# Token-half norms with experts in three sizes, and the first attention's copies ahead of its exponentials

## The edit

**Experts in three sizes.** A third form, THREE, has 96 slots. Its first 64 slots are one stationary operand used on both column halves as in SPLIT; its last 32 slots are stationary on four column quarters, with 128 moving columns each for gate and up and 256 for down, into a part of the bank of their own and into bank 5. Positions 0 and 6 become THREE, with ranks 1 and 2; position 3 stays FULL, with rank 0. The routing table gets a ninth seat (position 0's overflow beyond its second run) and 14 rows for 13.

**Copies first.** ScalarE copies turn(p-2), then cturn, then runs exp(p). The copies of `nsa_value` go to VectorE, behind `nsa_max(p)`. On TensorE cturn stands behind turn(p-2) at even p, one step earlier than before.

```diff
-KIND = [FULL, SPLIT, SPLIT, FULL, SPLIT, SPLIT, FULL, SPLIT]
-BY_SIZE = [0, 3, 4, 1, 5, 6, 2, 7]
+KIND = [THREE, SPLIT, SPLIT, FULL, SPLIT, SPLIT, THREE, SPLIT]
+BY_SIZE = [1, 3, 4, 0, 5, 6, 2, 7]
+SLOTS = {FULL: P, THREE: HALF + QUARTER, SPLIT: HALF}
-EXTRA = 4
+SEATS = EXPERTS + 1
+SPARE = EXPERTS + SEATS
+EXTRA = 5
...
-        if p >= 3 and (p - 3) % 2 == 0:
-            out.append(("nsa_cturn", (p - 3) // 2))
         if 2 <= p <= HEADS + 1:
             out += [("nsa_turn", 2 * (p - 2)), ("nsa_turn", 2 * (p - 2) + 1)]
+            if p % 2 == 0:
+                out.append(("nsa_cturn", (p - 2) // 2))
...
+                                elif kind is THREE:
+                                    mm_plain(b[lo, 0:T], XG[:, k, lo], w[:, k * 512:k * 512 + T], first, last, None)
+                                    mm_plain(b[hi, 0:T], XG[:, k, lo], w[:, k * 512 + T:(k + 1) * 512], first, last, None)
...
+                            if kind is THREE:
+                                for k in range(KT):
+                                    for c in range(4):
+                                        at = k * 512 + c * P
+                                        mm_plain(b[quarters[c], T:T + P], XG[:, k, HALF:HALF + QUARTER], w[:, at:at + P], k == 0, k == KT - 1,
+                                                 ("moe_gu" if i else used) if k == KT - 1 and c == 3 else None)
...
-                        turns = 4 if kind is FULL else 2
+                        turns = {FULL: 4, THREE: 3, SPLIT: 2}[kind]
...
+                        if kind is THREE:
+                            for f in range(4):
+                                h = ht[:, 2 * P + f * QUARTER:2 * P + (f + 1) * QUARTER]
+                                for c in range(4):
+                                    at = f * D + c * T
+                                    mm_plain(s.psum[quarters[c], 5, 0:T], h, w[:, at:at + T], u == 0 and f == 0,
+                                             u == FEJ - 1 and f == 3, used_down if f == 3 and c == 3 else None)
...
+            nsa_exp(1)
+            for p in range(2, HEADS + 2):
+                nsa_turned(p - 2)
+                if p < HEADS:
+                    nsa_exp(p)
...
-                n = 512 if kind is FULL else T
+                n = {FULL: 512, THREE: T + P, SPLIT: T}[kind]
...
+                elif kind is THREE:
+                    for n in range(2):
+                        half = slice(n * HALF, (n + 1) * HALF)
+                        ins = f(YG[0:HALF, n * 512:(n + 1) * 512], s.psum[half, 4, :])
+                    ins.then_inc(s.sem("moe_y"), 1)
...
+            for p in range(2, HEADS + 3):
                 if p < HEADS:
                     nsa_max(p)
-                nsa_scale(p - 1)
+                if p >= 4:
+                    nsa_mix(p - 4)
+                if p <= HEADS:
+                    nsa_scale(p - 1)
+            nsa_mix(HEADS - 1)
...
+                if kind is THREE:
+                    c = MOE_BASE + 3 * FEJ - 1
+                    eng.wait_ge(s.sem(f"used{c % RING}"), upto(3, c // RING + 1))
+                    for i in range(4):
+                        ins = eng.tensor_copy(YG[HALF:HALF + QUARTER, i * T:(i + 1) * T],
+                                              s.psum[i * QUARTER:(i + 1) * QUARTER, 5, 0:T])
+                    ins.then_inc(s.sem("moe_y"), 1)
```

More of the change, by code:

```diff
@@ L53 @@
 FULL = "full"
+QUARTER = P // 4
 SPLIT = "split"
-KIND = [FULL, SPLIT, SPLIT, FULL, SPLIT, SPLIT, FULL, SPLIT]
-BY_SIZE = [0, 3, 4, 1, 5, 6, 2, 7]
-ROOM = [P if k is FULL else HALF for k in KIND]
+THREE = "three"
+KIND = [THREE, SPLIT, SPLIT, FULL, SPLIT, SPLIT, THREE, SPLIT]
+BY_SIZE = [1, 3, 4, 0, 5, 6, 2, 7]
+SLOTS = {FULL: P, THREE: HALF + QUARTER, SPLIT: HALF}
+ROOM = [SLOTS[k] for k in KIND]
 LOOP_AT = 3
-EXTRA = 4
+SEATS = EXPERTS + 1
+SPARE = EXPERTS + SEATS
+EXTRA = 5
 ROWS = EXPERTS + EXTRA + 1
@@ L325, in host_layout @@
     put("z_t", np.ascontiguousarray(z.T))
-    for n, row in (("iota", np.arange(EXPERTS)), ("by_size", BY_SIZE), ("room", ROOM),
-                   ("before", np.tril(np.ones((EXPERTS, EXPERTS)), -1).ravel()),
-                   ("split_by", [0 if k is FULL else HALF for k in KIND]),
+    for n, row in (("iota", np.arange(EXPERTS)), ("by_size", BY_SIZE + BY_SIZE[:1]), ("room", ROOM + [ROOM[0] + P]),
+                   ("before", np.tril(np.ones((SEATS, SEATS)), -1).ravel()),
+                   ("split_by", [HALF if k is SPLIT else 0 for k in KIND]),
                    ("late", np.arange(EXPERTS) > LOOP_AT), ("row_no", np.arange(ROWS))):
@@ L960, in _ @@
             lo, hi = slice(0, HALF), slice(HALF, P)
+            quarters = [slice(QUARTER * c, QUARTER * (c + 1)) for c in range(4)]
             def expert(x, base, kind):
@@ L1023, in expert @@
                                 mm_plain(s.psum[lo, 4, :], h, left, first, last, None)
-                                mm_plain(s.psum[hi, 4, :], h, right, first, last, used_down if f == 3 else None)
+                                mm_plain(s.psum[hi, 4, :], h, right, first, last, used_down if f == 3 and kind is SPLIT else None)
+                        if kind is THREE:
[5 more added lines that the diff above has]
+                                             u == FEJ - 1 and f == 3, used_down if f == 3 and c == 3 else None)
                 eng.wait_ge(s.sem("sel_t_ready"), upto(1, 1))
@@ L1029, in expert @@
                         if a == 0:
-                            eng.wait_ge(s.sem("moe_y"), upto(2, n + 1))
-                        if kind is FULL:
-                            mm_plain(s.psum[:, 2 * a + n, :], sel_t[:, a * P:(a + 1) * P],
-                                     YG[:, n * 512:(n + 1) * 512], True, True, "moe_out")
+                            eng.wait_ge(s.sem("moe_y"), upto(2, 2 if kind is THREE else n + 1))
+                        if kind is not SPLIT:
+                            rows = slice(0, SLOTS[kind])
+                            mm_plain(s.psum[:, 2 * a + n, :], sel_t[rows, a * P:(a + 1) * P],
+                                     YG[rows, n * 512:(n + 1) * 512], True, True, "moe_out")
                         else:
@@ L2197, in _, with nsa_mix @@
             eng.wait_ge(own.sem, own.value)
-            for p in range(2, HEADS + 1):
+            def nsa_mix(p):
+                eng.wait_ge(product_ready, made("nsa_value", p))
+                eng.tensor_copy(MIX[:, 8 + p // 2, p % 2 * P:(p % 2 + 1) * P],
+                                bank_of("nsa_value", p)[:, 0:P]).then_inc(own.frees("nsa_value", p), 1)
+            for p in range(2, HEADS + 3):
                 if p < HEADS:
                     nsa_max(p)
-                nsa_scale(p - 1)
+                if p >= 4:
[3 more added lines that the diff above has]
+            nsa_mix(HEADS - 1)
             norms_by_half(1, "about", 2, (0, 0), vec("g_mix_post", 0, 8), 0, 1, vec("g_ffn_pre", 0, 8))
```

79 lines of the change are left out of this document (38 added, 41 removed).

## What the kernel has to compute

```python
# first attention, per head
p_s = softmax(masked q k^T)          # selected branch; the window branch alike
o   = g0 * o_c + g1 * o_s + g2 * o_w # o_c: compressed keys, 15 of them

def moe_swiglu(h, router_w, wg, wu, wd):
    logits = (t @ router_w).astype(jnp.float32)
    top_v, top_i = lax.top_k(logits, TOP_K)          # TOP_K = 2
    gates = jax.nn.softmax(top_v, axis=-1)
    ...
    for e in range(N_EXPERTS):                       # 8, each 1024 -> 3584 -> 1024
        out = out + combine[:, e:e + 1] * swiglu(t, wg[e], wu[e], wd[e])
```

## Baseline

| | us |
|---|---|
| median of 3 runs | 2672.34 (2668.37 to 2673.58) |
| the profiled execution's own time | 2673.03 |
| its span in the trace | 2671.2 |
| TensorE busy | 2457.8 (92% of the span) |
| VectorE, ScalarE busy | 792.8, 390.2 |
| weight loads busy (beside the matmuls) | 1757.8 |
| mean granted clock of TensorE | 0.969 |
| DMA, mean over the span | 242 GB/s, 646 MB in all |

### Profiler output for the unedited kernel

One profiled execution on the slowest core, in us unless ns is written; L12 is line 12 of the kernel. 1 busy time (PEld: TensorE's weight loads), 2 busy tenths in 40 slices (PEclk: granted clock), 3 DMA queues, 4 the chain that ended last, 5 costly groups with the idle time before them and its releaser, 6 DMA issues.

```text
span 2671.2 us, 29241 instructions
## 1 busy us (share of the span) xinstructions
PE 2457.8 (92%) x12410; PEld 1757.8 (66%) x12410; DVE 792.8 (30%) x1606; ACT 390.2 (15%) x887; POOL 0.2 (0%) x4
## 2 busy tenths in 40 slices
PE   2989899999999998998999989799988999879997
PEld 2876599889899885477888766544544445434454
DVE  5574426633947621333111332300000000000002
ACT  1122521002021002332001110200000001000002
POOL 0000000000000000000000000000000000000000
PEclk9989999999899999999999989799999999999999
DMA  9554036763747762214534100497999989999884
GB/s 394 216 209 173 1 127 252 284 252 132 275 193 300 298 252 110 79 64 181 221 142 158 64 0 1 196 394 290 406 427 427 377 300 378 428 427 393 306 350 201
DMA packets 44907, 646.24 MB, mean 242 GB/s; under 512 B 4976, under 2 KB 4976, under 8 KB 5104
## 3 DMA queue, kind: packets, MB, share of 16 engines
q1 hardware_dynamic: 43776, 636.51, 60.0%
q10 hardware_dynamic: 1008, 7.92, 0.8%
HBM read 643.36 MB, written 1.05 MB: 241 GB/s over the span
## 4 chain that ended last, share of the span: by engine, by line
PE 81%; DMA 11%; DVE 5%; ACT 2%; issue 1%; ACTq 0%; SPq 0%; DVEq 0%
PE psum L765 55%; PE psum L1040 24%; DMA ring<-in_stream 10%; DVE arena L1790 2%; ACT arena L1407 1%; DVE mod_acc L1796 1%; PE psum L769 1%; DMA arena<-in_x_t 1%; ACT TMP L1407 1%; DVE TMP L2099 1%; PE psum L1003 0%; DVE TMP L1790 0%; DVE rstd L2028 0%; DVE arena L1796 0%; DVE TMP L1793 0%
## 5 line engine op out<-in xcount | busy, mean ns | idle before, releaser
L765 PE MATMUL psum<-arena,ring 128*128 128x256 f32 (+2 forms) x6144 | 1184.0, 357 | 18.6 <-ACT arena L1407 16.4
L765 PEld LDWEIGHTS psum<-arena,ring 128*128 128x128 f32 (+1 forms) x6144 | 1038.6, 193 | 150.5 <-issue 33.0
L1040 PE MATMUL psum<-ring,arena 128*64 128x256 f32 (+2 forms) x3808 | 814.5, 469 | 50.9 <-DMA ring<-in_stream 41.7
L1040 PEld LDWEIGHTS psum<-ring,arena 128*64 128x64 f32 (+1 forms) x3808 | 388.3, 151 | 447.2 <-issue 323.4
L1796 DVE SCALAR_TENSOR_TENSOR mod_acc<-ring,small,mod_acc 128x512 f32<-128x512 f32 x336 | 252.6, 752 | 11.9
L1790 DVE TENSOR_TENSOR TMP<-TMP,psum 128x256 f32<-128x256 f32 (+1 forms) x56 | 29.2, 521 | 710.1 <-ACT TMP L1407 710.1
L1407 ACT ACTIVATE arena<-psum 128x512 f32<-128x512 f32 (+5 forms) x220 | 100.6, 481 | 491.3 <-PE psum L765 319.8
L1407 ACT ACTIVATE TMP<-psum 128x512 f32<-128x512 f32 (+2 forms) x74 | 36.6, 496 | 922.8 <-PE psum L1040 718.4
L765 PE MATMUL psum<-consts_sb,mod_acc 128*128 128x1 f32 x384 | 51.0, 255 | 63.4 <-DVE mod_acc L1796 57.9
L765 PEld LDWEIGHTS psum<-consts_sb,mod_acc 128*128 128x128 f32 x384 | 53.9, 209 | 66.6 <-issue 52.1
L1790 DVE TENSOR_TENSOR arena<-TMP,psum 128x512 f32<-128x512 f32 x37 | 25.5, 688 | 196.1 <-PE psum L765 193.1
(11 more groups left out here) (167 smaller groups left out, 1001.8 us busy)
## 6 DMA issues: line engine op xcount, KB each, us to landing
ring<-in_stream SPq DMA_DIRECT2D x303, 2048.0 KB, 11.6
arena<-in_tables ACTq DMA_DIRECT2D x2, 1024.0 KB, 4.8
R<-in_tables ACTq DMA_DIRECT2D x1, 1536.0 KB, 6.3
consts_sb<-in_consts ACTq DMA_DIRECT2D x1, 1310.0 KB, 17.5
arena<-in_x_t ACTq DMA_DIRECT2D x1, 1024.0 KB, 24.4
arena<-in_ctx_t ACTq DMA_DIRECT2D x1, 1024.0 KB, 4.8
out_t<-arena SPq DMA_DIRECT2D x1, 1024.0 KB, 3.9
vecs_sb<-in_vecs ACTq DMA_DIRECT2D x1, 792.5 KB, 9.9
```

The source lines that it names most:

```text
L765: ins = eng.matmul(out, lhsT, rhs, start=start, stop=stop)
L1040: ins = eng.matmul(out, lhsT, rhs, start=start, stop=stop)
```

## A guess before measuring

FULL experts were taken as bound by TensorE, SPLIT by the DMA weight stream, the first attention as waiting for ScalarE's copy. 2673.0 - 66 (experts) - 9.7 (attention) + 0.8 (routing table) gave 2598 us, range 2584 to 2640.

## On the chip

The edit saved 2.8% of the run time.

The changed kernel takes 2596.09 us (median of 4 runs, 2594.78 to 2597.89) against 2671.71 before (4 runs): a ratio of 0.9717, 95% interval 0.9702 to 0.9732, 75.6 us less. Forecast were 2598 within 2584 to 2640. The profiled execution took 2596.1 us, its span 2594.3, 76.9 under the span before. The sum came out right by 2 us because its terms' errors cancelled: the experts gave 10.5 us less than forecast, the attention and the stretch behind it 6.5 and 5.2 us more.

What follows compares the result with a forecast made beforehand.

Steps and rivals of the forecast that it cites:

- TensorE's block: Experts at positions 0 and 6: a THREE block takes 16.6 us, 4.4 less than FULL, with four quarters running at once.
- three at a time: Rival for THREE's narrow products: quarters overlap three at a time or loads cost a third more; 2622 us, chance 0.12.
- a floor of 56 ns a pass: Rival for THREE's narrow passes: none is shorter than 56 ns, +3.7 us a block; 2654 us, chance 0.07.
- two at a time: Rival for THREE's narrow products: only two quarters overlap, a block of 21.8 us; 2675 us, chance 0.05.
- none at all: Rival, the other side: THREE's quarters do not overlap, a block of 32.2 us; 2821 us, chance 0.07 shared with overflow.
- the gain lies between 31 and 36.9; I take 33, twice: Groups at positions 0 and 6: saving between TensorE's own 31 us and the stream's whole loss of 36.9; together -66 us.
- I count the waits alone: First attention: TensorE's 10.7 us of waits for ScalarE's copy go, without clock recovery; -9.7 us with the start's +1.
- if the clock stayed at 2.4 GHz: First attention's loop: TensorE's own work would take 8.0 us a period of two steps, against 8.8 otherwise.
- ScalarE's circle: First attention's loop: turn(p-1) waits for exp(p), which stands behind turn(p-2)'s copies; 7.8 us over two steps, just under TensorE's.
- The +1 for the start: First attention's start: cturn ahead of scores(3) waits for VectorE's compressed weights; slip of 2.8 us, 1 reaching the loop.
- Routing table: Ahead of the first expert: the larger table's operations cost 0 to 0.8 us more, taken as +0.8.
- Counts, copies of THREE at the end: Experts: the token counts still give 8 runs; THREE's added copies before scattering, some 1.6 us, are covered by the gather.

Runs made afterwards that it cites:

- e4: The changed kernel with positions 0 and 6 in SPLIT form, their tokens beyond the 64th left out: 2587.19 us, 0.9688 of the kernel before.
- e3: The changed kernel with 16 passes of one quarter in a row (down: 8) instead of 2: 2745.23 us, 1.0276 of the kernel before.
- e12: The changed kernel with eight passes of one quarter in a row (down: 8) instead of 2: 2700.44 us, 1.0108 of the kernel before.
- e7: The changed kernel with both SPLIT parts of gate and up first, then both narrow parts: 2593.37 us, 0.9713 of the kernel before.
- e5: The changed kernel with ScalarE's copy of cturn behind the exponentials again: 2631.02 us, 0.9833 of the kernel before.
- e8: The changed kernel with eight extra ScalarE copies behind the last exponentials, TensorE waiting for them before the output product: 2604.33 us, 0.9751 of the kernel before.
- e6: The changed kernel with the value copies back on ScalarE: 2603.90 us, 0.9751 of the kernel before.

## Afterwards

### Why the prediction was right, and where not

**TensorE's block: right.** 16.90 us for 16.6. The narrow work and its changes of tiling took 5.9 for 5.6: passes of 30.5 and 60 ns for 27 and 54, which hold part of the changes, and changes of 0.15 us for 0.08. The Trainium skill's rule that a change of tiling drains TensorE ("TensorEngine Tiling (Array Packing)", Key Properties) has its price here: 0.15 us, far from the whole pass of 0.38 that the forecast weighed. The rivals fall by the same rows: three at a time (+1.75 us a block; +0.3 seen), a floor of 56 ns a pass (30.5 seen), two at a time, none at all. The last one's condition, an issue that looks too short a way ahead, is real: from eight passes in a row this kernel would have been slower than before (2700 us), which is where that rival put the other side. The change was spared by the order in which its products were written, one product of each quarter in turn, and the forecast had argued this only from the halves: here it was right with some luck.

**Experts: mechanism right, size off, -66 for -55.5.** The step that failed is "the gain lies between 31 and 36.9; I take 33, twice". The upper end, 36.9, was measured in the middle group and taken over to the first, whose stream starts 8 us before the first matmul and has little to catch up: e4 shows that 28.5 was all there was. The lower end was TensorE's 7 x 4.4 = 31, in truth 7 x 4.13 = 28.9. Both groups gave close to it, -27.3 and -29.3. A further 1.1 us lie in the middle group and behind the last landing.

**Attention: mechanism right, size off, -9.7 for -16.2** (of which 1.1 before 245 us). TensorE's idle time fell by 9.9 us, as forecast. The step that failed is "I count the waits alone": the clock came back to 1.00 in the loop, and TensorE's busy time for the same passes fell by 6.3 us, which I had priced at 1.6 us in two periods and put into the range instead of the sum. The period is the 8.0 of "if the clock stayed at 2.4 GHz", measured 7.90, with TensorE's own rows touching each other. ScalarE's circle, 7.8 by estimate, ends just under it; with the value copies on ScalarE it ends last, at 8.14. The +1 for the start came as a wait of 2 us, inside the -16.2.

**Routing table: +0.8 for 0.** Its two operations grew as said, 2.79 to 3.18 and 1.68 to 1.90 us, but from the start of the first to the first expert matmul it is 5.93 us against 6.05 before.

**Counts, copies of THREE at the end: right.** 8 runs, 303 chunks, and no wait for them in the chain.

**The stretch between: 0 for -5.2.** Not in the sum at all; 3.9 of it go with the granted clock, and why is open. Together: -66 was 10.5 too much, -9.7, +0.8 and 0 were 6.5, 0.8 and 5.2 too little. The total was right to 2 us because they cancelled, and would not have been by its terms alone.

### What to carry to other kernels

Leftover slots can run on four column quarters at 3.6 times the rate of one, if the products are written so that no quarter gets more than four passes in a row; eight was already too many. A loss of the stream read in one group holds for that group: ask at each what the ring holds when it starts, and take the smaller of TensorE's saving and that loss. Where an engine waits in a short loop, look at the granted clock beside the wait: here removing 10.7 us of waits gave 16.2, and a late copy that brought 17.4 us of them cost 33.

### What the runs showed of the hardware

- Four quarters in float32: 30.5 ns a pass of 128 columns, where passes of one quarter start every 109 ns in e3: 3.6 times the rate. It falls by order alone to 67.6 ns with eight passes of a quarter in a row and 93 with sixteen.
- A quarter's first pass starts while three passes of the quarter before it, earlier in the program, have not yet started (e3, e12).
- A change between halves and quarters costs 0.15 us (e7: two fewer, 0.29 us a block).
- With waits of up to 2.4 us every 12 to 13.6 us the granted clock of the loop was 0.75 to 0.88 (e5); with waits of up to 1.7 us every 10.3 us it was 0.92 (before); with none, 1.00 (after).
- After one wait of 3.7 us (e8) the next 45 us ran at a granted clock of 0.94 for 1.00, and took 2.7 us longer.
- The same untouched work took 117.4 us (after) or 121.3 us (before, e6), by granted clock, depending on the kernel ahead of it.
